# Layer-0 modulation products moved from TensorE's weight ring to strips summed by VectorE

### Which function is being tuned?

```python
cond = jax.nn.silu(c)                       # (1, 1024)
for i in range(DEPTH_2):
    mod = cond @ ada_w[i] + ada_b[i]        # (1, 9 * 1024)
    sh0, sc0, g0, sh1, sc1, g1, sh2, sc2, g2 = jnp.split(mod, N_MOD, axis=-1)
    h = modulate(rmsnorm(x, pre_norm[i, 0]), sh0, sc0)
    ...
```

### What was edited?

Chunks 4, 0 and 1 leave the ring. Each is read as 8 strips of 128x1024 (512 KB) by GpSimd's queue into two buffers, 24 strips in all. VectorE multiplies a strip by the condition column (one value per partition) and adds it to a running sum, one strip behind each of merges 1 to 8 and 10, and one behind each recurrence chunk but one. When 8 strips are summed, TensorE adds up the partitions with a column of ones (`strip_sum`), ScalarE copies the row out and GpSimd stores it. Chunks 2 and 3 stay in the ring, as 8 units of 1 MB, all behind the output projection. The small loads at the start share their semaphores with the strips.

```diff
-ADA_UNITS, ADA_QUADS = 20, 3
-QUADS = 2, 0, 1
-EARLY = 1
+STRIP_CHUNKS, STRIP_BANKS = (4, 0, 1), (7, 7, 3)
+STRIPS, STRIP_SUMMED = 8 * len(STRIP_CHUNKS), len(STRIP_CHUNKS)
+PAIR_UNITS = 8
...
-STEPS += [("d_gate",), ("b_pre",)] + [("ada", n) for n in range(2)]
-STEPS += [_MERGE[8]] + [("ada", n) for n in range(2, EARLY_ADA)] + [_MERGE[9], ("d_attn",), _MERGE[10], ("d_intra",)]
+STEPS += [("d_gate",), ("b_pre",), _MERGE[8], _MERGE[9], ("d_attn",), _MERGE[10], ("d_intra",)]
...
+STRIPS_BEHIND = [(_MERGE[k], 1) for k in (1, 2, 3, 4, 5, 6, 7, 8, 10)]
+STRIPS_BEHIND += [(("merge_part", 11 + c // 4, c % 4), 1) for c in range(16) if c != 7]
+STRIP_SUMS = _MERGE[9], ("merge_part", 12, 3), ("merge_part", 15, 0)
...
+    strip_sum = rowbc[:, 2, :]
+    strip_in = rowbc[:, 3, :], yT[1][:, :, :].rearrange("p a b -> p (a b)")
...
+            def load_strip(k):                       # GpSimd
+                if k >= 2:
+                    pool.wait_ge(sem("strip_used"), k - 1)
+                load(strip_in[k % 2], strip_source(A, k), "strip_here%d" % (k % 2))
...
+            pool.wait_ge(sem("proj_out"), 2 * len(PROJ))
+            for k in range(STRIPS + 2):
+                if k < STRIPS:
+                    load_strip(k)
+                if k >= 9 and k % 8 == 1:
+                    store_strips(k // 8 - 1)
...
             def p_d_attn():                          # TensorE
                 t.see("d_q")
                 pe.wait_ge(sem("y2"), 4)
-                pe.wait_ge(sem("ada_out"), EARLY)
+                pe.wait_ge(sem("ada_out"), 1)
...
+            def p_strip_sum(c):                      # TensorE
+                pe.wait_ge(sem("strip_used"), 8 * c + 8)
+                if c:
+                    pe.wait_ge(sem("ada_out"), c)
+                for j in range(4):
+                    x = mm(P[32 * j:32 * j + 1, STRIP_BANKS[c], 0:256], ones[:, 0:1], strip_sum[:, 256 * j:256 * j + 256])
                 t.tell(x, "ada_used")
...
-                fill_ada(5)
+                fill_ada(2)
...
-                fill_ada(3)
+                fill_ada(1)
...
                 fill_ada(1)
                 x_taken()
                 find_slots()
-                fill_ada(3)
+                fill_ada(2)
...
-                fill_ada(2)
+                fill_ada(1)
                 t.see("sorting")
                 for q, bank in enumerate((7, 6, 2, 3)):
                     t.tell(gather_part(0, q, bank, 1, rows_lo), "x_sorted")
-                fill_ada(ADA_UNITS - late_ada[0])
+                fill_ada(PAIR_UNITS - late_ada[0])
...
+            def pair_out():                          # ScalarE
+                act.wait_ge(sem("ada_used"), ADA_USED)
+                act.wait_ge(sem("ada_stored"), 16 * STRIP_SUMMED)
+                f(ada_row[:, :], P[:, 0, :], ACT.Copy, "ada_out")
...
-                ada_drain(EARLY)
+                pair_out()
                 for q, bank in enumerate((7, 6, 2, 3)):
                     sorted_rows(0, q, bank)
                 for name in ("w_gate", "w_up"):
                     for half in range(2):
                         high_at(expert_at[name, 0, half])
-                ada_drain(EARLY + 1)
...
+            def v_strip(k):                          # VectorE
+                half, c, d = k % 2, k // 8, k % 8
+                if k == 0:
+                    v.see("cond")
+                if d == 0 and c:
+                    dve.wait_ge(sem("ada_used"), c)
+                dve.wait_ge(sem("strip_here%d" % half), (16 * 15 if half else 0) + 16 * (k // 2 + 1))
+                column = cols[:, V_C + d:V_C + d + 1]
+                if d == 0:
+                    ts(strip_sum, strip_in[half], column)
+                else:
+                    stt(strip_sum, strip_in[half], column, strip_sum, ALU.mult, ALU.add)
+                v.mark("strip_used")
```

More of the change, by code:

```diff
@@ L47 @@
 ADA_CHUNKS = 5
-ADA_UNITS, ADA_QUADS = 20, 3
-QUAD_UNITS = [list(range(8 * q, 8 * q + 8)) if q < 2 else [16, 17, 18, 19] for q in range(ADA_QUADS)]
-QUADS = 2, 0, 1
-BANKS = 7, 0, 1
-EARLY = 1
-ADA_ORDER = [k for q in QUADS for k in QUAD_UNITS[q]]
-EARLY_ADA = sum(len(QUAD_UNITS[q]) for q in QUADS[:EARLY])
+STRIP_CHUNKS, STRIP_BANKS = (4, 0, 1), (7, 7, 3)
+STRIPS, STRIP_SUMMED = 8 * len(STRIP_CHUNKS), len(STRIP_CHUNKS)
+PAIR_UNITS = 8
+ADA_USED, ADA_DRAINS = STRIP_SUMMED + PAIR_UNITS, STRIP_SUMMED + 1
 MOD_CHUNKS = {0: [(0, 5), (0, 6), (0, 7), (0, 8)], 2: [(1, 0), (1, 1), (1, 2), (1, 3)], 3: [(1, 4), (1, 5), (1, 6), (1, 7)], 5: [(1, 8)]}
@@ L143 @@
           _MERGE[30], ("out_parts", 5), _MERGE[31], ("out_parts", 6), ("out_parts", 7), ("tail_hi", 8), ("tail_hi", 9), ("tail_lo", 8), ("tail_lo", 9), ("angles",), ("sines",)]
+STRIPS_BEHIND = [(_MERGE[k], 1) for k in (1, 2, 3, 4, 5, 6, 7, 8, 10)]
+STRIPS_BEHIND += [(("merge_part", 11 + c // 4, c % 4), 1) for c in range(16) if c != 7]
+STRIP_SUMS = _MERGE[9], ("merge_part", 12, 3), ("merge_part", 15, 0)
+_k = 0
+for _step, _count in STRIPS_BEHIND:
+    _put(_step, [("strip", k) for k in range(_k, _k + _count)])
+    _k += _count
+for c, _step in enumerate(STRIP_SUMS):
+    _put(_step, [("strip_sum", c)])
 TAIL = 24
@@ L155, in merge_bank, with strip_source @@
     return TAIL_BANKS[k - TAIL] if k >= TAIL else k % 2
[L159 to L164, removed]
+def strip_source(A, k):
+    c = STRIP_CHUNKS[k // 8] * D
+    return A["ada_w_2"][0][k % 8 * 128:k % 8 * 128 + 128, c:c + D]
 def mod_source(A, layer, chunk, k):
@@ L223, in weight_loads @@
                 tail_at += range(first, len(out))
-        elif step == "ada":
-            ada(which[0])
     tail_at += range(len(out), len(out) + 4)
     square(A["w_out"][0])
-    for n in range(EARLY_ADA, ADA_UNITS):
-        ada(n)
+    for n in range(PAIR_UNITS):
+        ada_at.add(len(out))
+        out.append((A["ada_w_2"][0][n * 128:n * 128 + 128, 2 * D:4 * D].rearrange("(t p) n -> p t n", p=128), 1, 2 * D, 128))
     marks = {"moe": len(out), "ada": ada_at, "proj": proj_at, "tail": tail_at}
@@ L320, in build @@
     mod_raw = nc.dram_tensor("modulation_raw", (ADA_CHUNKS * D,), F32, kind="Internal").ap()
[L322 to L329, removed]
     def chunks_ahead(n):
@@ L717, in _, with store_strips @@
             g.mark("masks")
[L719 to L726, removed]
+            def load_strip(k):
+                if k >= 2:
+                    pool.wait_ge(sem("strip_used"), k - 1)
+                load(strip_in[k % 2], strip_source(A, k), "strip_here%d" % (k % 2))
+            def store_strips(c):
+                pool.wait_ge(sem("ada_out"), c + 1)
+                pool.dma_start(mod_raw[STRIP_CHUNKS[c] * D:STRIP_CHUNKS[c] * D + D].rearrange("(j n) -> j n", n=256), ada_row[0:128:32, 0:256]).then_inc(sem("ada_stored"), 16)
+            pool.wait_ge(sem("proj_out"), 2 * len(PROJ))
[4 more added lines that the diff above has]
+                    store_strips(k // 8 - 1)
             pool.wait_ge(sem("b_read"), 1)
             for k, name in enumerate(("ln1_g", "ln1_b", "ln2_g", "ln2_b")):
-                load(rowbc[:, k, :], A[name][0].partition_broadcast(128), "ln_here")
+                load(rowbc[:, k, :], A[name][0].partition_broadcast(128), "strip_here0")
             pool.wait_ge(sem("merged"), 4 * DT)
-            load(xs[:, :, :], A["x"][0].rearrange("(i p) d -> p i d", p=128), "ln_here")
+            load(xs[:, :, :], A["x"][0].rearrange("(i p) d -> p i d", p=128), "strip_here0")
             pool.wait_ge(sem("mixed"), 1)
@@ L739, in _ @@
             g.mark("masks")
-            for k in range(EARLY, ADA_QUADS):
-                store_quad(k)
-            pool.wait_ge(sem("ada_stored"), 16 * ADA_QUADS)
+            pool.wait_ge(sem("ada_out"), ADA_DRAINS)
+            pool.dma_start(mod_raw[2 * D:4 * D].rearrange("(j n) -> j n", n=512), ada_row[0:128:32, :]).then_inc(sem("ada_stored"), 16)
+            pool.wait_ge(sem("ada_stored"), 16 * ADA_DRAINS)
             load(modr[:, :], mod_raw.rearrange("(p q) -> p q", q=128), "modr_here")
@@ L848, in turn_normed @@
                     if n:
-                        pe.wait_ge(sem("ada_out"), ADA_QUADS + chunks_ahead(n))
+                        pe.wait_ge(sem("ada_out"), ADA_DRAINS + chunks_ahead(n))
                     if n == 0:
@@ L937, in p_cols @@
             def p_cols():
-                pe.wait_ge(sem("rows_here"), 16 * 13)
+                pe.wait_ge(sem("strip_here1"), 16 * 15)
                 t.tell(pe.transpose(P[:, 7, 0:128], rowst[:, :], ident[:, :]), "cols_psum")
@@ L1063, in p_d_end @@
             def p_d_end():
+                pe.wait_ge(sem("ada_out"), 2)
                 norm_sum(6, d_e)
@@ L1067, in p_b_rows @@
                 t.see("b_dve")
+                pe.wait_ge(sem("ada_out"), 3)
                 for i in range(2):
@@ L1232, in p_merge_part @@
                 merge_part(k, 3 * j, 3 * j + 3)
[L1234 to L1246, removed]
+            def p_strip_sum(c):
[4 more added lines that the diff above has]
```

(43 more changed lines are left out.)

21 lines of the change are left out of this document (9 added, 12 removed).

### What does the profiler show before the change?

How to read it: one execution, slowest core, us unless ns; L and a number is a source line. 1 busy time by engine, 2 the same in 40 slices (tenths; PEclk the granted TensorE clock), 3 DMA queues, 4 the chain that set the end, 5 groups by cost and what they waited for, 6 DMA issues and landing times.

```text
span 2003.3 us, 29999 instructions
## 1 busy us (share of the span) xinstructions
PE 1897.9 (95%) x11911; PEld 1629.4 (81%) x11911; DVE 1402.3 (70%) x1912; ACT 977.2 (49%) x1392; POOL 81.3 (4%) x173
## 2 busy tenths in 40 slices
PE   8999999999899999997999987999999999889998
PEld 7988787879488887886999873799989999848997
DVE  3873453636789888897788774578868886746755
ACT  4665411124477777774443544533454345564433
POOL 7000000000000000000000000000000000000000
PEclk9999999989899999998999988999999999999999
DMA  8553431107999999994888630489759967326653
GB/s 244 154 162 111 163 106 63 64 22 273 380 317 356 331 327 350 355 352 172 297 305 300 203 134 21 169 318 324 240 202 325 334 211 243 103 81 214 222 189 106
DMA packets 218567, 442.97 MB, mean 221 GB/s; under 512 B 12940, under 2 KB 163750, under 8 KB 201040
## 3 DMA queue, kind: packets, MB, share of 16 engines
q1 hardware_dynamic: 211888, 424.70, 61.2%
q0 software_dynamic: 6560, 16.63, 2.4%
HBM read 440.16 MB, written 1.14 MB: 220 GB/s over the span
## 4 chain that ended last, share of the span: by engine, by line
PE 65%; DVE 9%; ACT 5%; DMA 1%; issue 1%; SPq 0%; DVEq 0%; ACTq 0%
PE P L819 64%; ACT merged L1787 1%; DVE w_lo L2411 1%; DVE h L2364 1%; ACT w_hi L1821 1%; DVE xs L2364 1%; ACT sparse_slot L1787 1%; DVE proj L2364 1%; ACT st L1787 1%; DMA ring<-in_w_branch 0%; PE P L1446 0%; DMA ring<-in_w_gate 0%; DVE merged L2357 0%; DVE st L3084 0%; DMA ring<-in_w_up 0%
## 5 line engine op out<-in xcount | busy, mean ns | idle before, releaser
L819 PE MATMUL P<-x_parts,w_hi 128*128 128x256 f32 x2496 | 448.4, 282 | 2.7 <-DVE w_lo L2411 2.7
L2411 DVE TENSOR_TENSOR w_lo<-ring,w_hi 128x1024 fp32r<-128x1024 f32 x302 | 352.5, 1219 | 78.7 <-ACT w_hi L1821 78.2
L819 PEld LDWEIGHTS P<-x_parts,w_hi 128*128 128x128 f32 x2496 | 386.2, 188 | 14.1 <-issue 4.8
L819 PE MATMUL P<-w_hi,x_parts 128*128 128x256 f32 (+2 forms) x1504 | 369.8, 333 | 10.2 <-DVE w_lo L2853 5.1
L819 PE MATMUL P<-x_parts,w_lo 128*128 128x256 f32 x1248 | 350.5, 281 | 0.0
L1821 ACT ACTIVATE w_hi<-ring 128x1024 fp32r<-128x1024 f32 x302 | 299.4, 1051 | 100.2 <-DMA ring<-in_ffn_w_down 63.9
L2853 DVE TENSOR_TENSOR w_lo<-ring,w_hi 128x1024 fp32r<-128x1024 f32 x240 | 280.7, 1220 | 32.5 <-ACT w_hi L2060 29.7
L819 PEld LDWEIGHTS P<-w_hi,x_parts 128*128 128x128 f32 x1504 | 254.8, 189 | 43.7 <-issue 12.3
L2060 ACT ACTIVATE w_hi<-ring 128x1024 fp32r<-128x1024 f32 x240 | 240.6, 1052 | 90.5 <-DMA ring<-in_w_up 31.2
L819 PEld LDWEIGHTS P<-x_parts,w_lo 128*128 128x128 f32 x1248 | 235.1, 188 | 0.0
L819 PE MATMUL P<-w_lo,x_parts 128*128 128x256 f32 (+2 forms) x752 | 230.6, 330 | 0.0
(11 more groups left out here) (507 smaller groups left out, 2741.8 us busy)
## 6 DMA issues: line engine op xcount, KB each, us to landing
mod_w<-in_ada_w SPq DMA_DIRECT2D x52, 1024.0 KB, 11.1
ring<-in_ffn_w_up SPq DMA_DIRECT2D x44, 1024.0 KB, 10.0
ring<-in_ffn_w_down SPq DMA_DIRECT2D x44, 1024.0 KB, 5.1
ring<-in_w_in SPq DMA_DIRECT2D x40, 1024.0 KB, 5.8
ring<-in_w_gate SPq DMA_DIRECT2D x40, 1024.0 KB, 5.2
ring<-in_w_up SPq DMA_DIRECT2D x40, 1024.0 KB, 5.4
ring<-in_w_down SPq DMA_DIRECT2D x40, 1024.0 KB, 5.4
ring<-in_ffn_w_gate SPq DMA_DIRECT2D x40, 1024.0 KB, 5.6
```

The costliest lines, as they stand in the source:

```text
L819: return pe.matmul(o, l, r, start=start, stop=stop, **kw)
L2411: dve.tensor_tensor(w_lo[:, slot, c:c + half], ring[:, slot, c:c + half], w_hi[:, slot, c:c + half].bitcast(F32), ALU.subtract).then_inc(s ...
```

### How fast was the old version?

| | before |
|---|---|
| median of 3 runs | 1999.57 us (1998.72 to 2004.68) |
| profiled execution, its own time | 2005.0 us |
| its span in the profile | 2003.3 us |
| busy: TensorE, VectorE, ScalarE, GpSimd | 95%, 70%, 49%, 4% |
| 183 to 250 us (branch c, merges 1 to 9): TensorE, VectorE busy | 67.00, 28.57 of 67 us |
| 265 to 335 us (recurrence of branch d): TensorE, VectorE busy | 67.73, 27.75 of 70 us |
| 515 to 544 us (routing, to the first expert): TensorE busy, DMA share | 21.74 of 29 us, 1.01 |
| 575 to 910 us (experts): TensorE busy | 334.95 of 335 us |
| 512 KB row loads by GpSimd's queue (`rowbc<-in_ln_g`), issue to landing | 5.8 us |

### What was predicted before the run?

TensorE in program order was taken to set the time, and where it waits, a VectorE and ScalarE chain. 1999.6 + 6 (`d_attn` wait) + 1.3 (other sums) + 1 (late strips) - 1 (routing) = 2007 us, range 2000 to 2012.

### What happened to the run time?

The kernel now needs 0.97% more time.

The changed kernel takes 2023.94 us, the median of 12 runs (2011.59 to 2048.77); the kernel before takes 2003.7 us beside it, also in 12. The ratio is 1.0097 with an interval of 1.0077 to 1.0118: about 1% slower, against a forecast of 2007. In a second measurement it took 2022.77 us (five runs, 2015.15 to 2027.30), ratio 1.0085 [1.0050, 1.0120].

A forecast was written before the change was run, and what follows sets the result against it.

The forecast's parts named there:

- the first cause: Ahead of `d_attn`: the first partition sum needs the eighth strip, behind merge 8 on VectorE; merge 10 moves about 6 us.
- sums and late strips: Other two partition sums cost about 1.3 us; strips arriving late in the recurrence cost 1 us in all.
- The wait ahead of `d_attn`: Merge 8, strip, sum and ScalarE's copy let `d_attn` start near 263 instead of 256.6 us.
- Without them it only waits longer: Ahead of `d_attn`: without the four early units (3.6 us a pair), TensorE just waits longer for `gl_k`, 1.64 us before.
- The sum of the prediction: Whole kernel: 1999.6 + 6 + 1.3 + 1 - 1 = 2007 us.
- The routing: Before the experts: gate weights no longer queue (2.74 us), the pair's copy precedes `x_parts`; first expert matmul about 1 us earlier.
- The experts and what follows: From the first expert matmul on: the experts stay bound by TensorE; no term in the sum.
- The strips themselves: In the recurrence: a 1.2 us strip fits VectorE's 1.6 us gap, but with two buffers and 5.8 us landing some arrive late.

The follow-up runs named there:

- the late half: Kernel before with 8 ring units fewer behind the output projection and one copy ahead of `x_parts`, no strips, chunks 0 and 1 not computed: 2008.94 us, 1.0020.

### Why was the prediction wrong, though it said slower?

It forecast 2007 us with a range up to 2012; the kernel takes 2024. Four of these 17 us are the kernel before itself, which was put at 1999.6 us from three runs and took 2003.7 in twelve: a slow-down of 7 us was forecast, and 17 to 20 were measured. The direction and the first cause were right. The main cause that the runs show is a new wait of 6.5 us ahead of `d_attn`, and it was in the forecast. What the forecast lacked is a price for the time freed on TensorE, which it took to be free, and for the stages behind.

Between a profile of either kernel (executions of 2005.0 and 2022.77 us) the span grows by 17.8 us. From the start of branch d's chain to the first update of its state it is 7.6 us, where 6 were put down; in the recurrence 0.5, where 2.3 were put down for sums and late strips; from the output projection's parts to the first expert weights 2.4, where 1 was to be won; behind the first expert matmul 7.9, where nothing was put down. The rest cancels out.

**The wait ahead of `d_attn`: right.** The forecast was that the first partition sum, put ahead of `d_attn`, needs the eighth strip, which stands on VectorE behind merge 8, and that `d_attn` would start some 6 us late. Measured from `d_y`, the first VectorE operation of the chain, `d_attn` starts 25.8 us later, against 19.35 before: 6.5 us. With the sum moved behind merge 10 and no wait in `d_attn` it is 19.35 us again, and the kernel takes 2017.5 us (1.0060 [1.0035, 1.0085]) instead of 2023 to 2024. The wait is gone by the rows; the intervals of the two ratios overlap a little (1.0077 to 1.0118 with it). This is the largest cause that is shown by undoing it.

**"Without them it only waits longer": this step failed.** The prediction took the four early weight units, which ran ahead of `d_attn`, for work that fills a gap, and their removal for neither gain nor loss. (It put a unit at 0.9 us; by its own row of 3.60 us for a pair the early ones took 1.8 each, so 7.2 us were freed there.) But TensorE then stood idle for 14.83 us, the granted clock fell from 1.00 to 0.50 in that time, and the matmuls behind it ran at half speed: `d_attn` took 3.75 us instead of 2.05, the sum 1.03 instead of 0.61. The sum of the prediction has no term for this. That idleness is the cause is shown by filling the gap with matmuls of no use, the wait left as it was: the clock stayed at 1.00, `d_attn` took 2.02 us, and the stage up to the first state update 39.0 us instead of 41.4, so the idle gap costs 2.4 us there. The kernel took 2018.58 us (1.0063 [1.0042, 1.0084]), an interval that overlaps that of the changed kernel. The Trainium skill, on the page "TensorE: Matmul & The Clock Gate", section "What's actually happening", says that the slow clock is the default and that activity lifts it; the fall in this gap, to 0.50 in the window from 255 to 260 us in which TensorE did nothing, agrees.

**In some executions the clock falls in the recurrence too.** In one of two profiles of the changed kernel the recurrence took 63.4 us instead of 45.1, and 63.3 us in the kernel with the two later sums cut to one element each, though TensorE is recorded as busy there for 30.00 of 30 us at 0.50; that kernel took 2034.82 us (1.0141 [1.0102, 1.0180]). The rule cited above from the Trainium skill does not fit this fall as far as the records show activity, and the measurement decides. So it does not take the full second sum to set it off. Of the programs that keep both the wait and the idle gap ahead of it, 7 of 25 runs in the ratios took over 2028 us: four of four with the sums cut, three of 15 of the changed kernel, none of six with the places behind the output projection filled. Of the four programs that fill the gap or undo the wait it is none of 28, and of the kernel before none of 60. That points to the long gap, but it is a count over runs, and what sets off the fall was not found.

**The routing: wrong in sign.** The forecast was 1 us won, as the gate weights come earlier and the units removed sat mostly in gaps. The weights did come earlier: the 2.74 us that ScalarE waited for them are gone. But the copy of the pair of chunks left in the ring, which was said to stand ahead of the `x_parts` copies, was sized too small: it waits for the last unit, so those copies start 4.4 us behind the start of the last gather of rows instead of 0.8. That takes 3.6 us, more than was won, and the first expert matmul comes 10.6 us behind that start instead of 9.7. And the gaps left behind put the clock at 0.50 for 40 us when the late half was done alone in the kernel before; that kernel took 2008.94 us, ratio 1.0020 [1.0000, 1.0039], about 4 us lost with an interval from 0 to 8. Matmuls of no use in the freed places brought the clock there back to 0.90 in the kernel that also had the wait undone; in the changed kernel it is 0.76 there. But filling these places showed no gain of the whole, with the wait kept (2023.94 us, 1.0090 [1.0064, 1.0117]) or undone (1.0061 against 1.0060 without the filling), so how much of the loss of the whole change they hold is not shown.

**The experts and what follows: put down as unchanged, 7.9 us longer.** The two programs do the same work on TensorE behind the first expert matmul, 8682 recorded matmuls in each, and TensorE is busy for 3.9 us more and idle for 4.0 us more. One stretch is seen in all profiles. In 27 us at some 690 us behind the first expert matmul the mean granted clock is 0.75 in the four profiles whose part behind that matmul is longest (1465.2 to 1467.5 us), the changed kernel's among them, and 0.94 in the other seven (1459.6 to 1464.8 us); of before and of the changed kernel:

```profile
1233.00:1260.00 27.00, 24.77 (x71) 11.73 (x72) 8.15 (x7) 10.19 (x14) 0.00 (x0) 0.94 0.23 78
1243.00:1270.00 27.00, 23.08 (x58) 10.70 (x59) 7.20 (x8) 10.54 (x19) 0.00 (x0) 0.75 0.12 39
```

(Columns: window, its us, busy time and count of TensorE's matmuls, its weight loads, VectorE, ScalarE and GpSimd, the granted clock, the DMA share, GB/s.) What brings the clock down there, and whether the change does, is not shown: the first profile of the changed kernel, with 1462.9 us, has 0.94.

**The strips themselves: less than forecast.** For the other two sums 1.3 us and for late strips 1 us were put down. The recurrence grew by 0.5 us where the clock stayed up (45.6 against 45.1 us), with TensorE busy in all of a stretch of 35 us. The strips landed in 4.5 to 4.8 us, not 5.8; one still kept VectorE waiting for 1.92 us, and TensorE did not wait for it.

**What stays open.** With the wait undone and the routing filled, 2014.40 us remain, 1.0061 [1.0040, 1.0082], or 12 us more than the kernel before (11 between the medians). In that kernel's profile the span is 8.3 us longer: the first expert matmul comes 3.0 us later (the half clock ahead of `d_attn` 1.9, the sums 0.6, the routing 1.4, less 1.2 for an earlier start and the rest in between), and 5.3 us lie behind it, where TensorE does the same work in both. That last part differs by up to 8 us between the profiles of all these kernels, so one profile of each does not tell its cause. The kernel before shows such a drift too: with 0.5 us of narrow matmuls added to its recurrence it took 1462.8 us behind the first expert matmul instead of 1459.6, and about 4 us more in all by the ratio (1.0019 [1.0000, 1.0038]). Filling the remaining 10 us gap after the wait was undone gave no gain either (2021.44 us, 1.0089 [1.0067, 1.0112]); in its profile the clock stood at 0.50 for 34 us ahead of the first expert matmul and beyond it, and that stage took 97.4 us instead of 92.0.

### What carries over to other kernels?

Work that sits in a gap of TensorE is not always free to take away: read the granted clock of the gap and of the matmuls behind it, and give a fall of the clock a term of its own in the sum. When a partial result is moved to another engine, put the instruction that collects it, and the wait for its copy out of PSUM, behind the matmul on the path and not ahead of it; moving one sum behind one merge gave back 5 to 6 us of 17 to 20 here. When a copy is put ahead of copies on the path, ask what the copy itself waits for. Where runs of the same kernel spread over 20 us, trust their median over one profile, and use the profile for the stage that the change touches.

### What did the runs show of the hardware that was not expected?

With the two later sums cut, the granted clock fell to 0.50 at about 304 us in the recurrence and was still there from 345 to 350 us, while TensorE was recorded as busy for 30.00 us of the 30 from 310 to 340. Six matmuls of the same shape took 1.54 us before the fall and 2.91 us after it. So a TensorE that the records show as busy throughout is no proof of a high clock, and the clock has to be read for itself.

Matmuls of no use made the ones behind them faster: with 60 of them (120 in the records) in a gap of 14.8 us ahead of a wait that stayed, `d_attn` took 2.02 us instead of 3.75. The kernel took 2018.58 us instead of 2022.77 to 2023.94, with intervals that overlap.

The time of an execution and its mean granted clock go together: in the changed kernel 2011.59 us went with 0.972 and 2038.73 us with 0.959. This holds without telling which of the two brings about the other: idle time at the lower level counts in the mean as well.
